# A hybrid decoder step: setup in three lots of pages, each FFN in one stage, fp32 values in prompt attention

## The diff under test

- Setup: the tables' products run on operands rounded to fp32r; the pages come in three lots (16, 24, 24) in place of two of 32; x is scaled, rounded and split for FFN 1 here, beside the page products.
- FFN: the products of the second half follow those of the first in the same stage, with the first weights of the second half rounded ahead; the copies move beside the loads of the first half; the first weights of the mixer are loaded during FFN 1 out.
- Prompt attention: probabilities and values stay fp32, one product each in place of two; a column of ones beside the values gives the row sums; the subtractions on VectorE are gone.
- The first output weights of the mixer are loaded during sample attention, whose memsets move from GpSimd to VectorE.
- The last stage is gone: each chunk of 128 features is turned as soon as it has been added, copied by ScalarE and stored.
- Activation functions are run once ahead of their use ("prime").

```diff
...
+        def setup(nrm, pages, x, ahead):
+
+
+            FIRST, MIDDLE = 24, 40
...
+            lots = [(N_KV * FIRST, N_KV * (MIDDLE - FIRST)), (0, N_KV * FIRST), (N_KV * MIDDLE, NCOL - N_KV * MIDDLE)]
...
-                    load_pages(sp, 0, LATER, LATER // 2)
-                    load_pages(sp, 1, FIRST, 7)
-                    sp.wait_ge(s_ev, 13)
-                    load_pages(sp, 1, 0, FIRST // 2)
+                    load_pages(sp, 0, FIRST, 8)
+                    load_pages(sp, 2, MIDDLE, 2)
+                    sp.wait_ge(s_xt, 10)
+                    sp.wait_ge(s_g, 2)
+                    load_pages(sp, 1, 0, 12)
+                    load_pages(sp, 2, MIDDLE + 2, 10)
...
+                    act.wait_ge(mm[1], 2)
+                    for k in range(KD):
+                        act.activation(x.h[:, k, :], xT[:, k, :], ACT.Copy, scale=gain(k)).then_inc(s_xh, 1)
...
+                    for lot, (c0, n) in enumerate(lots):
+                        pe.wait_ge(ld_p[lot], 16 * lot_pages[lot])
                         for c in range(2):
-                            if batch == 0:
...
                             for d in range(0, HD, 2):
                                 for odd, half in ((0, 0), (0, 1), (1, 0), (1, 1)):
                                     r = slice(64 * half, 64 * half + 64)
...
                         nrm.add(dve, k)
+                    for k in range(KD):
+                        dve.wait_ge(s_xh, k + 1)
+                        dve.scalar_tensor_tensor(x.l[:, k, :], xT[:, k, :], gain(k), x.h_f32[:, k, :], ALU.mult, ALU.subtract).then_inc(s_xl, 1)
...
+
+                act.activation(primed[:, k:k + 1], eps_sb[:, 0:1], ACT.Ln)
 
...
+        def copies(sp, m, which):
+
+            if which == 0:
+                sp.dma_start(scr_t.ap()[bass.ds(2 * m, 2), :, :], scr_n.ap()[bass.ds(2 * m, 2), FIRST_T:FIRST_T + LEN_T].unsqueeze(1)
+                             .to_broadcast([2, P, LEN_T])).then_inc(s_tables, 16)
+            else:
+                sp.dma_start(out["s_win_kv"][0, bass.ds(m, 1), 0:WINDOW - DEC_SEQ].rearrange("b t h c d -> b t (h c d)"),
+                             io["cache_win_kv"][0, bass.ds(m, 1), DEC_SEQ:WINDOW].rearrange("b t h c d -> b t (h c d)")).then_inc(s_out, 16)
...
+                    if beside is not None:
+                        with sp.Fori(0, KD) as m:
+                            for j in range(2):
+                                for side in range(2):
+                                    sp.wait_ge(s_l[side], 2 * m + 2 + j)
+                                    ex.load(sp, side, 2 * m + 2 + j)
+                                beside(sp, m, j)
+                    with sp.Fori(2 if beside is None else 2 + 2 * KD, KF) as c:
...
+                    for s in range(2):
+                        pieces.load(sp, s, 0)
+                    if early is not None:
+                        sp.wait_ge(mm[1], KF)
+                        early(sp)
+                    with sp.Fori(1, KD) as m:
+                        for s in range(2):
+                            sp.wait_ge(o_l[s], m)
+                            pieces.load(sp, s, m)
+                    if not last:
+                        sp.wait_ge(o_mm[1], KD)
+                        ahead(sp)
+                    else:
+                        for j in range(KD // 2):
+                            c0 = 2 * P * j
+                            sp.wait_ge(s_kept, 2 * j + 2)
+                            sp.dma_start(out["y_prompt"][0, 0:2 * P, c0:c0 + 2 * P].rearrange("(i p) n -> p i n", p=P),
+                                         ynat[:, 0:2, c0:c0 + 2 * P]).then_inc(s_out, 16)
+                            sp.dma_start(out["y_sample"].rearrange("b t d -> (b t) d")[:, c0:c0 + 2 * P],
+                                         ynat[0:NS, 4, c0:c0 + 2 * P]).then_inc(s_out, 16)
+                        outs[0] += 3 * KD // 2
+                        sp.wait_ge(s_out, 16 * outs[0])
 
...
+                    pe.wait_ge(s_prod, KF - 1)
+                    pe.wait_ge(s_hl, KF - 2)
+                    for i in turns(pe, True, KD // 2):
+                        for c in range(2):
+                            m = 2 * i + c
+                            for s in range(2):
+                                pe.wait_ge(o_l[s], m + 1)
+                                if s == 0 and not (known(m) and m < 2):
+                                    pe.wait_ge(o_ev, m - 1)
+                                for k in range(kp):
+                                    if known(m) and m == 0 and s * kp + k >= KF - 2:
+                                        pe.wait_ge(s_hl, s * kp + k + 1)
+                                    end = product(pe, 2 * c, ow[s], k, h, s * kp + k, s == 0 and k == 0, s == 1 and k == kp - 1)
+                                end.then_inc(o_mm[s], 1)
...
+                            act.wait_ge(s_turn, k + 1)
+                            c0, b = k * P, 2 * (k % 4)
+                            act.copy(ynat[:, 0:4, c0:c0 + P], PS[:, b, :].rearrange("p (i n) -> p i n", i=4))
+                            act.copy(ynat[0:NS, 4, c0:c0 + P], PS[0:NS, b + 1, 0:P]).then_inc(s_kept, 1)
+                            if k % 2:
+                                act.wait_ge(s_kept, k + 1)
+                                act.dma_start(out["y_prompt"][0, 2 * P:4 * P, c0 - P:c0 + P].rearrange("(i p) n -> p i n", p=P),
+                                              ynat[:, 2:4, c0 - P:c0 + P]).then_inc(s_out, 16)
 
...
+                self.first = part("mk_raw_first", 7168, KD, self.WP)
+                self.s_first = sem("mk_first")
...
                     def values(t):
                         G, j = tiles[t]
                         kv, br, i = groups[G]
-                        pe.wait_ge(S["l"], t + 1)
+                        pe.wait_ge(S["h"], t + 1)
                         if j == 0:
-                            pe.wait_ge(S["vl"], 2 * kv + br + 1)
+                            pe.wait_ge(S["v"], 2 * kv + br + 1)
+                            pe.wait_ge(S["one"], 1 + kv % 2)
                             if G >= 2:
                                 pe.wait_ge(S["m"], G - 1)
                         for g in range(GQA):
-                            for w, p in enumerate((pth, ptl)):
-                                m = pe.matmul(PS[:, BO + G % 2, g * P:(g + 1) * P], p[t % RING][:, g, :], v2[kv % 2][:, br, j, :],
-                                              start=(j == 0 and g == 0 and w == 0), stop=(j == i and g == GQA - 1 and w == 1),
-                                              skip_group_check=True)
+                            m = pe.matmul(PS[:, BO + G % 2, g * (HD + 1):(g + 1) * (HD + 1)], pt[t % RING][:, g, :], va[kv % 2][:, br, j, :],
+                                          start=(j == 0 and g == 0), stop=(j == i and g == GQA - 1), skip_group_check=True)
                         m.then_inc(S["pv"], 1)
+                    kt_transposes(pe, 6, nat[0:NS, 2, 4, :]).then_inc(S["kt0"], 1)
...
+                            keys(0, 0)
+                    state_roots()
+                    keys(0, 1)
                     act.wait_ge(C["mm"], 1)
                     act.copy(raw[:, 1, :], PS[:, 1, 0:P]).then_inc(C["raw"], 1)
-                    for br in range(2):
...
-                    def rest(t):
-                        dve.wait_ge(S["h"], t + 1)
-                        dve.tensor_tensor(ptl[t % RING][:, :, :].rearrange("p g n -> p (g n)"), PS[:, BT + t % 2, :],
-                                          pth[t % RING].bitcast(F32)[:, :, :].rearrange("p g n -> p (g n)"), ALU.subtract).then_inc(S["l"], 1)
-
-                    def invert(G):
-                        dve.wait_ge(S["e"], 4 * G + 4)
-                        dve.reciprocal(coef[:, G % 4, :], total[:, G % 4, :]).then_inc(S["rc"], 1)
-
...
+                        if b == 5:
+                            for q in range(2):
+                                mo_first.load(sp, q)
...
-                    pool.memset(vn[:, :, :, :], 0.0).then_inc(S["z"], 1)
-                    pool.memset(qbd[:, :, :, :], 0.0).then_inc(S["z"], 1)
...
+                    dve.memset(vn[:, :, :, :], 0.0).then_inc(S["z"], 1)
+                    dve.memset(qbd[:, :, :, :], 0.0).then_inc(S["z"], 1)
```

More of the change, by code:

```diff
@@ L253, in setup, with load_pages @@
             cache = io["cache_cmp_kv"].rearrange("a n p h c d -> (a n) p (h c d)")
-            LATER = ALL_PAGES // 2
-            def load_pages(eng, batch, first, count):
+            def load_pages(eng, lot, first, count):
                 with eng.Fori(0, count) as j:
@@ L259, in load_pages @@
                     eng.dma_start(pg[:, bass.ds((j + first) * 512, 512)],
-                                  cache[bass.ds(page, 1), :, :].rearrange("a p n -> (a p) n")).then_inc(ld_p[batch], 16)
+                                  cache[bass.ds(page, 1), :, :].rearrange("a p n -> (a p) n")).then_inc(ld_p[lot], 16)
```

(121 more changed lines are left out.)

421 lines of the change are left out of this document (153 added, 268 removed).

## What the kernel has to compute

```python
def rmsnorm(x, g):
    y = xf * lax.rsqrt(jnp.mean(xf * xf, axis=-1, keepdims=True) + EPS)
    return (y * g.astype(jnp.float32)).astype(x.dtype)

def swiglu(x, w_in, w_out):
    gate, up = jnp.split(x @ w_in, 2, axis=-1)
    return (jax.nn.silu(gate) * up) @ w_out

def ffn_sublayer(x, pre_g, post_g, w_in, w_out):
    return x + 0.5 * rmsnorm(swiglu(rmsnorm(x, pre_g), w_in, w_out), post_g)
...
    p_w = masked_softmax(s_w, w_mask)
    o_w = jnp.einsum('bkgts,bskd->btkgd', p_w, wkv[..., 1, :].astype(f32))
...
    o = g[..., 0:1] * o_c + g[..., 1:2] * o_s + g[..., 2:3] * o_w
...
    past_cmp = cache_cmp[page_table].reshape(b, npb, BLK, N_KV_HEADS, 2, ATT_HEAD_DIM)
...
    out = jnp.einsum('bnlhcd,lcde->bnhce', kv_blocks, w_cmp, preferred_element_type=jnp.float32)
```

## Baseline

| | |
|---|---|
| median of three runs | 2040.44 us (2038.26 to 2042.26) |
| profiled execution, its own time | 2035.06 us |
| span of the profile | 2033.2 us |
| TensorE busy | 1806.4 us (89%) |
| VectorE busy | 852.5 us (42%) |
| ScalarE busy | 616.6 us (30%) |
| GpSimd busy | 137.8 us (7%) |
| mean granted TensorE clock | 0.933 |
| HBM, mean over the span | 98 GB/s |

### Profiler output for the unedited kernel

How to read it: one execution, slowest core, us unless ns; L and a number is a source line. 1 busy time by engine, 2 the same in 40 slices (tenths; PEclk the granted TensorE clock), 3 DMA queues, 4 the chain that set the end, 5 groups by cost and what they waited for, 6 DMA issues and landing times. The chain is left out here.

```text
span 2033.2 us, 35712 instructions
## 1 busy us (share of the span) xinstructions
PE 1806.4 (89%) x14587; PEld 1687.7 (83%) x14587; DVE 852.5 (42%) x1544; ACT 616.6 (30%) x1086; POOL 137.8 (7%) x173
## 2 busy tenths in 40 slices
PE   5989999988969989989967898798797999998995
PEld 4769999988968989987746787665797899998995
DVE  3134444422142125735565777543525344443224
ACT  0222222212133212225344766333523322222221
POOL 0000000000000000101200222433000000000000
PEclk8999999999979989998876979898898999999998
DMA  9412222245521343312260001454321222232221
GB/s 306 159 35 83 83 83 83 72 137 162 158 83 42 109 99 83 81 51 60 73 146 11 22 22 63 140 167 150 111 83 32 63 83 83 85 89 83 85 72 47
DMA packets 254286, 186.99 MB, mean 92 GB/s; under 512 B 29476, under 2 KB 225312, under 8 KB 253443
## 3 DMA queue, kind: packets, MB, share of 16 engines
q1 hardware_dynamic: 247720, 176.57, 29.6%
q10 hardware_dynamic: 6460, 8.94, 1.3%
HBM read 174.04 MB, written 24.81 MB: 98 GB/s over the span
## 5 line engine op out<-in xcount | busy, mean ns | idle before, releaser
L451 PE MATMUL PS<-f_x_h,f_w_h 128*128 128x288 f32 x1408 | 302.6, 297 | 24.4 <-DVE f_w_l L751 14.0
L451 PE MATMUL PS<-f_x_h,f_w_l 128*128 128x288 f32 x1408 | 300.5, 295 | 0.0
L451 PE MATMUL PS<-f_x_l,f_w_h 128*128 128x288 f32 x1408 | 300.4, 295 | 0.0
L451 PEld LDWEIGHTS PS<-f_x_h,f_w_h 128*128 128x128 f32 x1408 | 227.5, 189 | 26.9 <-issue 17.8
L451 PEld LDWEIGHTS PS<-f_x_l,f_w_h 128*128 128x128 f32 x1408 | 226.9, 189 | 0.0
L451 PEld LDWEIGHTS PS<-f_x_h,f_w_l 128*128 128x128 f32 x1408 | 226.9, 189 | 0.0
L719 ACT CAST f_w_h<-f_raw 128x1024 fp32r<-128x1024 f32 x88 | 92.3, 1049 | 423.1 <-PE PS L451 385.7
L451 PE MATMUL PS<-f_h_h,f_out_w_h 128*128 128x288 f32 x704 | 154.0, 301 | 23.2 <-DVE f_out_w_l L597 23.2
L451 PE MATMUL PS<-f_h_l,f_out_w_h 128*128 128x288 f32 x704 | 152.5, 299 | 0.0
L451 PE MATMUL PS<-f_h_h,f_out_w_l 128*128 128x288 f32 x704 | 152.5, 299 | 0.0
L597 DVE TENSOR_TENSOR f_out_w_l<-f_out_raw,f_out_w_h 128x1408 fp32r<-128x1408 f32 x32 | 51.9, 1626 | 212.6 <-ACT f_out_w_h L578 212.6
(11 more groups left out here) (394 smaller groups left out, 3425.8 us busy)
## 6 DMA issues: line engine op xcount, KB each, us to landing
f_raw<-in_ffn_w_in SPq DMA_DIRECT2D x88, 512.0 KB, 3.7
f_out_raw<-in_ffn_w_out SPq DMA_DIRECT2D x32, 704.0 KB, 14.0
arena<-in_cache_slc_kv SPq DMA_DIRECT2D x64, 256.0 KB, 3.1
mq_raw<-in_w_in SPq DMA_DIRECT2D x20, 512.0 KB, 3.8
arena<-in_cache_cmp_kv ACTq DMA_DIRECT2D x32, 256.0 KB, 13.4
arena<-in_cache_cmp_kv SPq DMA_DIRECT2D x32, 256.0 KB, 12.8
arena<-in_cache_win_kv SPq DMA_DIRECT2D x8, 1024.0 KB, 7.3
mo_raw<-in_w_out SPq DMA_DIRECT2D x16, 512.0 KB, 3.5
```

The costliest lines, as they stand in the source:

```text
L451: m = pe.matmul(PS[:, bank + half, 0:HALF], a[:, wk, :], b[:, xk, half * HALF:(half + 1) * HALF], start=start and j == 0, stop=stop and j ...
```

## Timing with the edit

Run time went down by 3.7%.

| | before | after |
|---|---|---|
| median, same chip | 2041.35 us (2038.26 to 2049.63, 4 runs) | 1965.91 us (1964.3 to 1972.74, 4 runs) |
| span of the profile | 2033.2 us | 1963.7 us |
| TensorE busy | 1806.4 us | 1772.0 us |
| VectorE busy | 852.5 us | 789.3 us |
| mean granted TensorE clock | 0.933 | 0.947 |

The ratio is 0.9631 (95% interval 0.9594 to 0.9667): 75 us faster. The forecast was 1937 us, within 1895 to 1975 us. The time lies in the range, 29 us above the forecast: the change gave 75 us of the 103 that were added up.

What follows compares the result with a forecast made beforehand. TensorE, busy for 89% of the span, was taken as the bound. Waits 50, rounding x and joining FFN halves 15, last stage 8 and prompt attention 35, less 5 for page lots, sum to 103 us: 1937 us, within 1895 to 1975.

Steps and rivals of the forecast that it cites:

- TensorE bounds the kernel, so time goes where its work shrinks or its waits end: Whole kernel: TensorE is busy for 89% of the span, so only less TensorE work or ended waits save time.
- One fp32 product of 65 columns in place of two of 128 takes 40 us in place of 85: Prompt attention: 320 fp32 products at 125 ns each, priced from sample attention, replace 640; 45 us less of TensorE.
- 35 us from prompt attention: Prompt attention: with 45 us less of TensorE and ScalarE as the next bound, 35 us counted as gain.
- Some 50 us less of VectorE: Prompt attention: VectorE's work falls by some 50 us, beside 45 us less of TensorE, so ScalarE becomes the next bound.
- The waits for FFN output weights, 23.2 us, go: FFN: waits for the rest of the output weights, now loaded without copies beside them or a barrier ahead; 23.2 us.
- About 50 of 73.5 us of waits go: Five TensorE waits total 73.5 us; about 50 expected to go, since normalisation still stands between FFN and mixer.
- 14.4 us ahead of the last transposes go, and 8 us more from overlapped stores: Kernel's end: the 14.4 us wait is aimed at; copies and stores overlapping the last additions give 8 us more.
- The pages' wait of 13.3 us is shortened by a smaller first lot: Setup: TensorE's 13.3 us wait for the cached pages, one of five waits aimed at, shortens with a smaller first lot.
- More, smaller lots cost 5 us: Setup: more, smaller lots of page products may cost some of the gain back; 5 us taken off.
- FFN 1, FFN 2 and the mixer's waits (23.2 + 12.0 + 10.6 + 15, less the 23.5 held back): Waits for FFN output (23.2), first mixer (12.0) and first output weights (10.6); rounding x in setup and joining FFN halves (15).

## Afterwards

### Why the time came out 29 us above the forecast

The kernel took 1965.9 us in place of 2041.4, where 1937 us were forecast. Two causes make more than half of the gain, and each was shown from both sides, by a run that took it away from the kernel before and one that put it back into the kernel after. What is missing against the forecast lies in setup, which became 8.9 us longer in place of shorter because the compression weights are loaded twice (taking that load away gave 11.2 us), and at the end, where 22.4 us were counted and 4.9 us came.

- VectorE's subtraction in prompt attention. It stood between ScalarE's copy of a turned tile of probabilities and TensorE's use of it. Taken away alone from the kernel before, it shortened prompt attention from 224.7 to 197.2 us and the kernel from 2037.7 to 2013.4 us; put back alone into the kernel after, it lengthened prompt attention from 191.9 to 213.3 us. The stretch itself moves: with the subtraction untouched and only the copies moved, it took 217.8 us. So the subtraction is worth some 21 to 27 us. Whether it costs by its place in the chain or as some 48 us of load on VectorE, which then also reads the scores later, was not told apart.
- The copies of the bias table and the window cache. Beside the loads of FFN 1 out they put the landing of a 704 KB piece of weights at 14.9 us before, against 4.6 us after. Put back alone into the kernel after, they cost 18.6 us from FFN 1 out to the mixer's wide products; moved alone in the kernel before, they gave 14.2 us there.

The rest is small pieces that no run took apart: 9 to 14 us in FFN 1, where the halves were joined and the mixer's weights come earlier (its 27.9 us less the 14.2 to 18.6 us of the copies), 6.0 us in the stretch that holds FFN 2 (which took 562.0 to 570.7 us in three profiles with the old stages and 556.0 to 562.9 us in five with the new), 4.9 us at the end, 7.2 us in sample attention (of which a profile with sample attention unchanged also showed 5, so little of it is the change's). Setup took 8.9 us back.

The prediction point by point; the steps are given in short.

- **TensorE bounds the kernel, so time goes where its work shrinks or its waits end**: right as far as it goes, but it left out a third way, the clock. In prompt attention TensorE's busy time fell from 189.3 to 169.8 us with as many instructions: the granted clock rose from 0.86 to 0.94 while its idle time fell from 34.7 to 22.2 us, and busy time times clock stayed at 162.8 and 159.6 us. Of the 32.8 us, some 20 are busy time and 12.5 idle time.
- **One fp32 product of 65 columns in place of two of 128 takes 40 us in place of 85**: wrong, and this is the step that failed in kind. It read 64 instructions of the trace, 125 ns each in sample attention, as 64 products of the program, but each such fp32 product stands there as two instructions. 320 products are 640 instructions, which at the same 125 ns make 80 us, and 80.3 us were measured against the 85 us estimated for the pairs. A tile of four heads went from 0.93 to 0.81 us at full clock (from the first product of one tile to the next instruction behind its last, in the timeline). The Trainium skill, "FP8 and Floating Point Precision", section "TensorE Precision Notes", says that true fp32 takes 4 passes through the array; the trace shows two instructions for a product and not what is within them, and it agrees that one product for two does not halve the time, at 0.81 against 0.93 us with half the columns.
- **35 us from prompt attention**: right in size (32.8 us), and that was luck: 45 us less of TensorE's work were to give it, and the pairs kept as they were gave 27.5 us of it as soon as the subtraction was gone. "Some 50 us less of VectorE" stands beside it (it was 53 us), but only to say that ScalarE becomes the next bound; no time was counted for it.
- **The waits for FFN output weights, 23.2 us, go**: right, all of them. 17.5 us of them stood in FFN 1 out, and moving the copies alone left 5.7 us of those, the one wait at the barrier.
- **About 50 of 73.5 us of waits go**: too high. By the same rows some 36 us went: those 23.2 us, 8.4 ahead of the last transposes, 3.7 ahead of the mixer's first product and 0.3 ahead of the pages. The wait ahead of mixer out stayed at 10.6 us although its weights now come during sample attention: ahead of it ScalarE squares a row tile (1.06 us), loads a function table (1.28 us) and rounds two chunks of x (1.23 us) before it rounds the weights (1.04 us), the same chain with the same times as before. The row named VectorE as the releaser, and not a DMA. The wait ahead of the mixer's first product went from 12.0 to 8.3 us; it now ends with the rounding rest of x behind the normalisation, and not with that of the weights.
- **14.4 us ahead of the last transposes go, and 8 us more from overlapped stores**: 22 us were counted and 4.9 us came. TensorE's idle 14.4 us was the time in which ScalarE took the root (2.7 us) and VectorE scaled and added eight chunks behind it, 11.3 us in all. Those 11.3 us stand in both kernels, so the transposes begin earlier and end no earlier than the last addition. What stands behind that addition shrank from 11.5 to 5.6 us, and 1 us was lost ahead of the root. This is read from the two traces; no run tested it.
- **The pages' wait of 13.3 us is shortened by a smaller first lot**: wrong for this kernel. The same diff loads the 2 MB of compression weights a second time where VectorE had copied them, and that load is issued on ScalarE's queue while x is loaded on SyncE's: the median 512 KB piece of x landed after 18.4 us in place of 7.6. x was turned from 29.2 us on and the first lot of 16 pages was there at 50.4 us, where 32 pages had been there at 49.4 us. With the copy on VectorE again both came almost 10 us earlier, so that the smaller lot did shorten the way to the first page product, by 8.6 us; FFN 1 began at 128.9 in place of 140.1 us, and the kernel took 1959.2 us.
- **More, smaller lots cost 5 us**: the size was near and the cause another. Page products cost the same in total (74.3 us busy before, 75.7 us after), but five gaps of 8.4 us in all came in between while the page loads kept the DMA engines full, in the first lot 128 matmuls and their 128 weight loads apart. With the old lots of 32 pages, whose products are twice as wide as those of the first lot, the same loads ran beside the products and no gap is seen. The Trainium skill, "Runtime: NRT & Kernel Launch", section "Instruction fetch mechanics", says that instructions are fetched in blocks of 256 and that this is mostly hidden. The block agrees with the spacing in the first lot; the last gap comes behind 256 matmuls. That they are fetches was not tested, and if they are, they were not hidden here.

In sums, the forecast's 103 us against the 69.5 us between the two profiles. The 23.5 us of waits that the forecast held back (73.5 less 50) are set against the FFNs and the mixer, for which it gave the reason:

| term | forecast | came | difference |
|---|---|---|---|
| prompt attention | 35 | 32.8 | -2.2 |
| the end (14.4 + 8) | 22.4 | 4.9 | -17.5 |
| setup (13.3 for the pages, less 5) | 8.3 | -8.9 | -17.2 |
| FFN 1, FFN 2 and the mixer's waits (23.2 + 12.0 + 10.6 + 15, less the 23.5 held back) | 37.3 | 33.9 | -3.4 |
| sample attention and the rest | 0 | 6.8 | +6.8 |

So the two mis-sized terms are the end and setup. That the sum of the others came close is in part luck, by what is said above of prompt attention.

### What to carry to other kernels

Before a wait is counted as gained, follow the engine that it names back through its own chain: an earlier load ends only waits that end in a load, and where the last engine starts earlier, only the work behind the chain that it follows ends earlier. Count products in the program before a price is taken from a row of the trace, since one fp32 product was two instructions there. A step of 0.69 us between two engines of a pipeline can cost more through TensorE's clock than through idle time (put back, it added 8 us of idle time and 13 us of busy time), and a large copy belongs beside loads that have slack (in FFN 1 in it cost nothing that the profiles show), not beside those that a stage waits for. Ask of every load that a change adds what it shares the DMA engines with: 2 MB in place of a copy by VectorE cost 11 us of setup.

### What the runs showed of the hardware

- The granted clock, whose levels are 1.2 and 2.4 GHz, was lower over prompt attention in the kernels in which TensorE had more idle time. With the subtraction it was 0.86 in the kernel before and 0.89 where it was put back into the kernel after (34.7 and 30.4 us idle), without it 0.94 in both kernels (27.4 and 22.2 us idle). Busy time times clock was 162.8, 162.6, 159.4 and 159.6 us. The same code moves: the kernel before with only its copies moved had 0.89 there, and 217.8 us in place of 224.7. Within one loop two stretches of 42 us with 4.0 and 4.6 us idle ran at 0.81 and 1.00.
- The kernel before ran from 2022 to 2045 us in 18 of 19 runs, and with the copies moved from 2015 to 2034 us over 10. Without the subtraction it ran from 2010 to 2020 us over 10. That the subtraction makes the spread was not tested further.
- Half the columns gave little in a short product of 128 rows. At full clock an fp32 instruction of 65 columns took 0.10 us (0.81 us for eight), an fp32r one of 128 columns 0.12 us (0.93 us for eight), so that half the columns, in another type, gave an eighth. TensorE's weight loads are busy for 154 of 192 us in this stretch; that they set this price was not tested.
- A load on one queue slowed loads on another. With 2 MB more on ScalarE's queue the 512 KB pieces of x on SyncE's landed after 18.4 us in place of 7.9 (7.6 in the kernel before).
